# A bias mask on GpSimd, and three reorderings at the layer boundaries and in attention

### What does this kernel compute?

```python
def attention_mixer(h, w_in, rel_bias, w_out):
    ...                                   # 8 heads of each kind, 64 wide
    out_a = chunked_relpos_attention(qa, ka, va, rel_bias)
    out_b = stick_breaking_attention(qs, ks, vs)
    return jnp.concatenate([out_a, out_b], axis=-1) @ w_out

# chunked_relpos_attention, per head:  softmax(q k^T / 8 + bias, masked by chunk) v
# stick_breaking_attention, per head:
        z = q k^T / 8
        log_beta = jax.nn.log_sigmoid(z)
        log_1m_beta = jnp.where(causal, jax.nn.log_sigmoid(-z), 0.0)
        after = lax.cumsum(log_1m_beta, axis=3, reverse=True) - log_1m_beta
        w = jnp.where(causal, jnp.exp(log_beta + after), 0.0)

# at every boundary between the parts of the second block:
    x = x + rmsnorm_2(m, norm_mix_post[layer])
    h = rmsnorm_2(x, norm_ffn_pre[layer])
```

### What does the change do?

Four edits. GpSimd adds the mask to the whole of BT in two operations, behind the first `post_sum(6)`, and VectorE's sixteen additions go. In ScalarE's and in VectorE's order for the stick-breaking heads, `weights` comes ahead of `keys` of the pair before, and half of the filling is moved between the two heads of a pair. At the boundaries the scaling of chunk c+1 is issued ahead of the addition of chunk c.

```diff
@@ GpSimd's program
             post_sum(6)
+            pool.wait_ge(bias_in, 48)
+            p.tensor_tensor(BT[:, :, 0:P], BT[:, :, 0:P], causal_neg[:, 0, 0:P].unsqueeze(1).to_broadcast([P, HEADS, P]), ALU.add)
+            p.tensor_tensor(BT[:, :, P:TW], BT[:, :, P:TW], causal_neg[:, 1, :].unsqueeze(1).to_broadcast([P, HEADS, SEQ]),
+                            ALU.add).then_inc(bt_ready, 1)
             pre_sum()
@@ ScalarE, attention
                         soft(h)
                         soft(h + 1)
-                        n4, n5 = banks.n[4], banks.n[5]
                         filled(FILLED[g + 1][0])
+                        weights(h, banks.n[4])
                         if g >= 0:
                             keys(2 * g)
+                        weights(h + 1, banks.n[5])
+                        if g >= 0:
                             keys(2 * g + 1)
-                        weights(h, n4)
-                        weights(h + 1, n5)
@@ VectorE, boundary
                 last = len(CHUNKS) - 1
+                scaled(0)
                 for c in range(len(CHUNKS)):
-                    scaled(c)
+                    if c < last:
+                        scaled(c + 1)
                     added(c)
                     if gain and c >= 1:
                         lower_parts(c - 1)
@@ VectorE, attention
                         v.memset(RST[:, P:TW], 1.0)
+                        dve.wait_ge(bias_in, 48)
                         v.tensor_copy(IDR[:, :], ident)
...
                     q_or_k(k0 + j, j, 8 + j, RING)
                     lo_upto(k0 + j + LEAD)
-                    if j == 0:
-                        dve.wait_ge(bias_in, 48)
-                    v.tensor_tensor(BT[:, j, 0:P], BT[:, j, 0:P], causal_neg[:, 0, 0:P], ALU.add)
-                    v.tensor_tensor(BT[:, j, P:TW], BT[:, j, P:TW], causal_neg[:, 1, :], ALU.add).then_inc(bt_ready, 1)
@@ VectorE, stick-breaking heads
                 for g in range(-1, 3):
+                    first = (FILLED[g + 1][0] + 1) // 2
                     stick(2 * g + 2)
                     if g >= 1:
                         lower_pair(g - 1)
+                    filled(first)
                     stick(2 * g + 3)
-                    filled(sum(FILLED[g + 1]))
+                    filled(sum(FILLED[g + 1]) - first)
                 n.next(score_ready, HEADS)
-                wait(bt_ready, HEADS)
+                wait(bt_ready)
```

### Where does the old version spend its time?

One profiled execution on the slowest core, in us unless ns is written; L12 is line 12 of the kernel. 1 busy time (PEld: TensorE's weight loads), 2 busy tenths in 40 slices (PEclk: granted clock), 3 DMA queues, 4 the chain that ended last, 5 costly groups with the idle time before them and its releaser, 6 DMA issues.

```text
span 1626.6 us, 23880 instructions
## 1 busy us (share of the span) xinstructions
PE 1505.0 (93%) x9902; PEld 1304.3 (80%) x9902; DVE 954.4 (59%) x1538; ACT 770.2 (47%) x1212; POOL 116.5 (7%) x143
## 2 busy tenths in 40 slices
PE   6999999899999998899999888988999989899997
PEld 4767676787877776677888888878999978799997
DVE  6546875345453646586376557765666458767652
ACT  6434444442324454544444545665544358644442
POOL 0000000000000021000000011002221020122200
PEclk9899999899999999999999999999999999999999
DMA  9113333222322242332244445424665634445551
GB/s 369 67 60 122 126 97 128 68 78 78 89 68 101 91 160 80 114 91 78 78 132 141 142 162 203 149 65 155 184 189 187 190 133 143 143 146 192 184 187 58
DMA packets 58266, 212.57 MB, mean 131 GB/s; under 512 B 6384, under 2 KB 7536, under 8 KB 58032
## 3 DMA queue, kind: packets, MB, share of 16 engines
q1 hardware_dynamic: 56832, 205.29, 38.2%
q0 software_dynamic: 1328, 5.77, 1.1%
HBM read 209.98 MB, written 1.05 MB: 130 GB/s over the span
## 4 chain that ended last, share of the span: by engine, by line
PE 78%; DVE 12%; ACT 6%; DMA 3%; issue 1%; POOL 0%; SPq 0%; ACTq 0%; DVEq 0%; POOLq 0%
PE B L592 50%; PE B L608 7%; PE B L1001 7%; DVE WL L1781 3%; PE B L715 3%; DMA RAW<-wstream 3%; ACT WH L1196 3%; PE B L984 1%; PE B L1012 1%; PE B L795 1%; DVE M L2219 1%; PE B L782 1%; PE B L617 1%; DVE X L2226 1%; PE B L912 1%
## 5 line engine op out<-in xcount | busy, mean ns | idle before, releaser
L1781 DVE TENSOR_TENSOR WL<-RAW,WH 128x1024 fp32r<-128x1024 f32 x384 | 470.5, 1235 | 435.1 <-ACT WH L1196 434.1
L592 PE MATMUL B<-XH,WH 128*128 128x256 f32 (+1 forms) x1632 | 518.8, 318 | 11.6 <-ACT Z L1263 5.4
L592 PE MATMUL B<-XH,WL 128*128 128x256 f32 (+1 forms) x1632 | 503.9, 309 | 0.0
L592 PE MATMUL B<-XL,WH 128*128 128x256 f32 (+1 forms) x1632 | 503.7, 309 | 0.0
L1196 ACT ACTIVATE WH<-RAW 128x1024 fp32r<-128x1024 f32 x384 | 396.4, 1053 | 143.0 <-DMA RAW<-wstream 142.6
L592 PEld LDWEIGHTS B<-XH,WH 128*128 128x128 f32 x1632 | 311.1, 191 | 47.0 <-issue 15.8
L592 PEld LDWEIGHTS B<-XL,WH 128*128 128x128 f32 x1632 | 311.1, 191 | 20.5 <-issue 4.8
L592 PEld LDWEIGHTS B<-XH,WL 128*128 128x128 f32 x1632 | 310.9, 191 | 16.8
L608 PE MATMUL B<-XH,WH 128*128 128x256 f32 (+1 forms) x208 | 74.6, 358 | 33.6 <-DVE XL L2231 21.2
L1001 PE MATMUL B<-HH,WL 128*128 128x256 f32 x304 | 85.1, 280 | 0.0
L1001 PE MATMUL B<-HL,WH 128*128 128x256 f32 x304 | 85.1, 280 | 0.0
(11 more groups left out here) (320 smaller groups left out, 2533.3 us busy)
## 6 DMA issues: line engine op xcount, KB each, us to landing
RAW<-wstream SPq DMA_DIRECT2D x384, 512.0 KB, 3.5
X<-x_t SPq DMA_DIRECT2D x1, 2048.0 KB, 18.1
SW<-small POOLq DMA_DIRECT2D x2, 896.0 KB, 10.5
SW<-small POOLq DMA_DIRECT2D x2, 768.0 KB, 9.0
BT<-rel POOLq DMA_DIRECT2D x1, 1024.0 KB, 15.6
X<-consts POOLq DMA_DIRECT2D x1, 768.0 KB, 10.1
out_t<-X SPq DMA_DIRECT2D x3, 256.0 KB, 2.4
C<-consts SPq DMA_DIRECT2D x1, 624.0 KB, 13.7
```

Source lines behind the costliest of these rows:

```text
L592: last = mm(out, w, x, start=i == 0, stop=i == len(pairs) - 1)
L1781: v.tensor_tensor(lo_of(h), raw_of(h), hi_of(h).bitcast(f32), ALU.subtract).then_inc(lo_ready, 1)
```

### How long did it take before?

| what | value |
|---|---|
| time of the profiled execution | 1628.4 us |
| its span | 1626.6 us |
| granted TensorE clock, mean | 0.966 |
| TensorE busy | 1505.0 us, 93% |
| VectorE busy | 954.4 us, 59% |
| ScalarE busy | 770.2 us, 47% |
| GpSimd busy | 116.5 us, 7% |
| chain of waits, TensorE's share | 78% |
| boundary before attention: TensorE busy in 985 to 1000 us | 11.20 of 15.00 us, clock 0.80 |
| TensorE busy in 1000 to 1025 us | 25.00 of 25.00 us |
| TensorE busy in 1040 to 1065 us | 25.00 of 25.00 us |
| bias additions on VectorE (L2300, L2301), median | 285 ns x8 and 420 ns x8, 1007.0 to 1022.2 us |
| transfer BT<-rel of 1024 KB, issue to landing | 15.6 us |

### Did it help?

The kernel now needs 0.72% more time.

The kernel with the change takes 1644.77 us (median of 7 runs, 1642.89 to 1649.15) against 1633.04 us before (7 runs, 1628.4 to 1638.94). The ratio is 1.0072, with a 95% interval of 1.0053 to 1.0091: about 12 us slower.

What follows compares the result with a forecast made beforehand. The prediction took TensorE to bound the kernel and summed +7 (bias additions), -1 (scaling ahead) and -0.5 (stick-breaking orders) to about +5.5 us, giving 1638.5 us, with a range of 1630 to 1645 us.

Steps and rivals of the forecast that it cites:

- The bias additions on GpSimd block VectorE in the boundary before attention, 7 us.: Boundary before attention: VectorE stands still while GpSimd adds, about 8 us, nearly all becoming TensorE idle; taken as +7 us.
- an overlap with VectorE's splitting of weights: Boundary before attention: the bias transfer may land while VectorE still splits weights; one reason given for 7 us, not 8.
- a lower clock: Boundary before attention: TensorE may lose a little clock; the other reason given for taking 7 us, not 8.
- a pair of XL operations of 1.92 us: Boundary before attention: a pair starting at 990.25 takes 1.92 us, one alone 0.48; read as VectorE delayed by GpSimd.
- The additions that VectorE loses in the projections free nothing, as TensorE is always busy there.: Where the bias additions sat, 1000 to 1025 us: TensorE is always busy, so taking 5.6 us off VectorE frees nothing.
- The scaling taken ahead gives 0.07 us per chunk, 0.3 us per boundary and 1 us over all the boundaries.: All boundaries: scaling ahead of the addition hides 0.07 us per chunk, -1 us overall; TensorE can absorb the delayed first XL.
- TensorE doesn't wait from 1040 to 1065 us, so earlier exponentials and split fills give 0.5 us at most.: Stick-breaking heads: TensorE doesn't wait there, so earlier exponentials and split fills gain 0.5 us at most, counted as -0.5.

### Why was the prediction partly right?

The forecast was 1638.5 us, a little slower but within 1%, in a range of 1630 to 1645. The measured 1644.77 us (+0.72%) is within 1%, and inside the range by 0.2 us only. The main cause of the outcome, the new order of work in the stick-breaking heads, wasn't in the sum as a loss: made alone, it takes 10.3 us more (1641.71 us, ratio 1.0063).

- **The bias additions on GpSimd block VectorE in the boundary before attention, 7 us.** Right in mechanism, and near in size. With this part alone the kernel took 1637.23 us (+5.9), and the boundary, from its first scaling of M to the last XL, grew from 11.2 to 17.3 us. Two VectorE operations of 0.42 us took 2.57 and 4.60 us beside GpSimd's additions. The additions were sized from shorter ones at 2.6 and 5.3 us; placed where VectorE isn't in their way they take 2.40 and 4.62 us, 7.0 together. The forecast came from 8 down to 7 for two other reasons, an overlap with VectorE's splitting of weights and a lower clock. VectorE didn't stand still for the whole of it: one of its operations got through between the two additions. One reading behind the step was loose: a pair of XL operations of 1.92 us was held against a single one of 0.48, and an undisturbed pair takes 0.88. The Trainium skill, "GPSIMD Engine Reference", section "3.1 Elementwise — side-by-side cycle accounting", gives 4.50 us for an addition of 2048 float32 columns, which the 4.62 to 4.67 us here bear out. Moved behind the boundary, the same two additions cost nothing (1629.0 us, ratio 0.9991), so it was their place on the path and not the engine.
- **The additions that VectorE loses in the projections free nothing, as TensorE is always busy there.** Right. With the additions on GpSimd behind the boundary VectorE is rid of the same 5.6 us, and the ratio is 0.9991, with 1 within its interval.
- **The scaling taken ahead gives 0.07 us per chunk, 0.3 us per boundary and 1 us over all the boundaries.** Right in sign, too small by a factor of more than four: alone it gave 4.6 us (ratio 0.9972), 3.4 of them visible in the traces. Two things were too small. The operations draw nearer by 0.12 us per chunk and not 0.07, 0.6 us for a boundary and 1.0 at one of them; and 0.3 us at each of five boundaries is 1.5 us and not 1.
- **TensorE doesn't wait from 1040 to 1065 us, so earlier exponentials and split fills give 0.5 us at most.** This is the step that failed. That an engine doesn't wait bounds what a change can gain there. It says nothing of what the change can lose, and the two orders were never checked for that. Before, ScalarE copied PT, the turned weights of one pair of heads, while VectorE was still at the next pair: the copies were done 1.8 us before TensorE asked for them (1043.26 and 1045.02 us), so the path from the scores to the product that weighs the values didn't hold the next pair's work. With the copies behind the exponentials it does: 8.15 us from scores to product in a round in which TensorE has 7.8 us of work. With half of the filling also moved between the two heads (0.33 + 1.20 us of it lie in the path) it is 9.9 us. TensorE then waits for PT in three rounds, 5.7 us in all, its clock falls to 0.62 for 4.3 us, and the stretch goes from 36.2 to 44.9 us.

The two big errors had opposite signs: 10.3 us of loss that was left out, and 3.6 us too little gain. That the measured time fell inside the range is luck: by these numbers, a scaling that gained only the 1 us of the forecast would have left some 1648 us, outside. The loss of 8.7 us in the stretch is shown by the two orders made together with the rest untouched; that each of them alone costs little (ratios 1.0005 and 1.0022, together 2.7 in a thousand against 6.3) is shown as well. How much of the stretch's 8.7 us the clock takes isn't shown apart: TensorE idles for 6.6 us of them and is busy for 2.1 us more with the same 300 products.

### What carries over to other kernels?

A stretch in which the bounding engine never waits has nothing to gain from shorter waits, and it may have little to spare: under 1.8 us in the round looked at here, and the list of waits shows nothing of it. Before reordering an engine beside it, add up the chain of each round (who needs what of the next round) and compare it with the bounding engine's work between the same two events. Two reorderings that each cost little can cost much together, since the first spends the slack and most of the second is then paid. Work moved to GpSimd blocked VectorE where their operations met here (0.42 us operations took 2.57 and 4.60 us), so put it where TensorE has enough to do and VectorE's results aren't awaited.

### What did the runs show of the hardware that wasn't expected?

- VectorE and GpSimd took turns by whole instructions: with two additions on GpSimd, 3.04 and 4.67 us, one VectorE operation came to its end just behind each of them. Without the scaling ahead these were a scaling of M (2.57 us) and the addition to X that waits for it (4.60 us); with the scaling ahead they were two scalings without a wait between them, 2.56 and 4.71 us.
- An operation with one SBUF input was held as well: R2Q<-R (TENSOR_SCALAR, 128x256), 0.29 us alone, took 2.52 us beside GpSimd's second addition, with the additions moved behind the boundary. The Trainium skill, "SBUF — State Buffer", section "Who interferes with whom", names tensor_scalar among those that can take the shared pair of ports; the trace agrees.
- With the kernel before, a VectorE operation of 0.68 us that depends on the one ahead of it starts 0.72 us behind it; with the scaling ahead, an independent one starts 0.60 us behind. Over 25 chunks of five boundaries that alone is about 3 us.
